# Output projection tile by tile, with the next norm, its turning and the router's logits inside

## The edit

The output projection goes tile by tile, both halves of the columns of a tile together, with both halves of `w_out` waited for ahead of it. After a tile's two sums ScalarE and VectorE norm it; TensorE turns it after the next tile's first half, and makes its logits after the next tile's second half, with the turned tokens held in TensorE and the router's weights moving. The logits come out with tokens on the partitions, so they aren't turned back. The first expert's row split goes from GpSimd to VectorE, behind two weight remainders that now wait for the gather. In the modulation at the start, the lower bounds and the norm's scale come after product 6 and the norm's tiles in pairs after products 7 to 9.

```diff
@@ dve_mod
-                if g == 1:
-                    norm_scale(dve, layer, 0)
-                if 3 <= g < 3 + NT:
-                    norm_tile(dve, layer, 0, g - 3)
+                if g == 6:
+                    lower_bounds()
+                    norm_scale(dve, layer)
+                if 7 <= g < 10:
+                    for i in (2 * g - 14, 2 * g - 13):
+                        norm_tile(dve, layer, i)
@@ pe_out
-            for g in range(2):
-                w = staged(pe, layer, len(GROUPS) + g)
-                for n, i in enumerate(outs):
-                    u = len(outs) * g + n
-                    if u >= 6:
-                        pe.wait_ge(wov.sem, wov.n(layer, u - 5))
+            pe.wait_ge(gbev.sem, gbev.n(layer, 4))
+            w = [staged(pe, layer, len(GROUPS) + g) for g in range(2)]
+
+            def turn_rows(n):
+
+                pe.wait_ge(normed.sem, normed.n(layer, NT + n + 1))
+                for f in range(KT):
+                    ins = nc.tensor.transpose(ps[:, 6 + f // 4, (f % 4) * P:(f % 4 + 1) * P],
+                                              xn2[:, outs[n], f * P:(f + 1) * P], ident)
+                    if f % 4 == 3:
+                        ins.then_inc(normT.sem, 1)
+
+            def logits(n):
+
+                pe.wait_ge(hT_a.sem, hT_a.n(layer, 4 + n + 1))
+                pe.wait_ge(hT_v.sem, hT_v.n(layer, 4 + n + 1))
+                i = outs[n]
+                for f in range(KT):
+                    ins = nc.tensor.matmul(ps[:, 4, i * NE:(i + 1) * NE], lhsT=hT2[:, f, :], rhs=rw[:, layer, f, :],
+                                           start=(f == 0), stop=(f == KT - 1))
+                if n == len(outs) - 1:
+                    ins.then_inc(logit.sem, 1)
+
+            for n, i in enumerate(outs):
+                for half in range(2):
+                    u = 2 * n + half
+                    if u >= 4:
+                        pe.wait_ge(wov.sem, wov.n(layer, u - 3))
                     for f in range(KT):
-                        ins = nc.tensor.matmul(ps[:, u % 6, :], lhsT=yT[:, f, i * P:(i + 1) * P], rhs=w[:, f, :],
+                        ins = nc.tensor.matmul(ps[:, u % 4, :], lhsT=yT[:, f, i * P:(i + 1) * P], rhs=w[half][:, f, :],
                                                start=(f == 0), stop=(f == KT - 1))
                     ins.then_inc(wo.sem, 1)
+                    if n:
+                        (turn_rows, logits)[half](n - 1)
...
+            turn_rows(len(outs) - 1)
+            logits(len(outs) - 1)
@@ act_out
+            for n, i in enumerate(outs):
+                act.wait_ge(wov.sem, wov.n(layer, 2 * n + 2))
+                nc.scalar.activation(xn2[:, i, :], x[:, i, :], ACT.Square, accum_out=ss[:, i:i + 1]).then_inc(sumsq.sem, 1)
+                act.wait_ge(rstd.sem, rstd.n(layer, 1 + n + 1))
+                link_act(nc.scalar.activation(rs[:, i:i + 1], ss2[:, i:i + 1], ACT.Ln))
+                nc.scalar.activation(rs[:, i:i + 1], rs[:, i:i + 1], ACT.Exp, scale=-0.5).then_inc(act_rs.sem, 1)
...
+                act.wait_ge(normT.sem, normT.n(layer, 8 + 2 * n + 1))
+                v = 1 if i < NT_CTX else 0
+                for f in range(4):
+                    ins = nc.scalar.activation(hT2[:, f, :], ps[:, 6, f * P:(f + 1) * P], ACT.Identity,
+                                               scale=modC[:, 3, f, v:v + 1], bias=modC[:, 2, f, v:v + 1])
+                ins.then_inc(hT_a.sem, 1)
@@ dve_experts
-            low(0, -2)
             dve_choose(dve, layer)
 
             dve.wait_ge(gath.sem, gath.n(layer, 16))
-            for p in range(-1, 2):
-                low(0, p)
+            low(0, -2)
+            low(0, -1)
+            dve.wait_ge(xe_a.sem, xe_a.n(layer, 1))
+            xs = (xsplit2 if folded(layer) else xsplit3)[0]
+            nc.vector.tensor_tensor(xs[:, :, 1, :], xe[:, :, 0:rows_e], xs[:, :, 0, :].bitcast(F32),
+                                    ALU.subtract).then_inc(xe_p.sem, 1)
+            low(0, 0)
+            low(0, 1)
@@ pool_program
                 for e in range(2):
-                    split_x(e)
+                    if e:
+                        split_x(e)
```

More of the change, by code:

```diff
@@ L316, in trunk_program @@
         hi = [share(f"hi{i}", at, 2 * FF) for i, at in enumerate((31616, 34432, X_AT, X_AT + 2 * FF))]
-        hT2 = view(11264, KT, TOK)
+        hT2 = view(16384, KT, P)
         xn2 = view(22528, NT, D)
@@ L323, in trunk_program @@
         weight = view(40608, CAP)
-        affT = view(41824, TOK)
         xtok = view(22528, D)
@@ L360, in trunk_program @@
         sumsq = sem("sumsq", 12)
-        rstd = sem("rstd", 2)
-        act_rs = sem("act_rs", 2)
+        rstd = sem("rstd", 1 + NT)
+        act_rs = sem("act_rs", 1 + NT)
         normed = sem("normed", 12)
-        normT = sem("normT", 16)
-        hT_a = sem("hT_a", 8)
-        hT_v = sem("hT_v", 8)
+        normT = sem("normT", 8 + 2 * NT)
+        hT_a = sem("hT_a", 4 + NT)
+        hT_v = sem("hT_v", 4 + NT)
         w_hi = sem("w_hi", len(GROUPS))
@@ L446, in trunk_program @@
         wov = sem("wov", 12)
-        logitT = sem("logitT", 1)
-        logitT_v = sem("logitT_v", 1)
         logit = sem("logit", 1)
@@ L666, in scalar_program @@
             for layer in range(DEPTH):
-                act_norm(act, layer, 0)
+                act_norm(act, layer)
                 act_proj(act, layer)
@@ L672, in scalar_program, with act_norm @@
                 act_out(act, layer)
-                act_norm(act, layer, 1)
                 act_experts(act, layer)
-        def act_norm(act, layer, which):
+        def act_norm(act, layer):
             act.wait_ge(s_in.sem, 16 * (N_IN - N_FIRST))
-            if which == 0 and layer:
+            if layer:
                 act.wait_ge(scat.sem, scat.n(layer - 1, 16 * NE))
@@ L685, in act_norm @@
                 act.wait_ge(x_in.sem, 48)
-            if which == 1:
-                act.wait_ge(x_in.sem, (32, 64)[layer])
-            outs = list(out_tiles(layer))
             for i in range(NT):
-                if which == 1 and i in outs:
-                    act.wait_ge(wov.sem, wov.n(layer, len(outs) + outs.index(i) + 1))
-                nc.scalar.activation((xn if which == 0 else xn2)[:, i, :], x[:, i, :], ACT.Square, accum_out=ss[:, i:i + 1]) \
+                nc.scalar.activation(xn[:, i, :], x[:, i, :], ACT.Square, accum_out=ss[:, i:i + 1]) \
                     .then_inc(sumsq.sem, 1)
[L695 to L699, removed]
+            act.wait_ge(rstd.sem, rstd.n(layer, 1))
             link_act(nc.scalar.activation(rs[:, 0:NT], ss2[:, 0:NT], ACT.Ln))
             nc.scalar.activation(rs[:, 0:NT], rs[:, 0:NT], ACT.Exp, scale=-0.5).then_inc(act_rs.sem, 1)
[L702 to L708, removed]
+            if layer == 0:
                 act.wait_ge(modmm.sem, modmm.n(layer, N_MOD - 2))
@@ L712, in act_norm @@
             for f in range(0, KT, 2):
-                act.wait_ge(normT.sem, normT.n(layer, 8 * which + f + 1))
+                act.wait_ge(normT.sem, normT.n(layer, f + 1))
                 if f == 0:
@@ L717, in act_norm @@
                 for v, (bank, c0, n) in enumerate(((b + 1, CTX, LAT), (b, 0, CTX))):
-                    ins = nc.scalar.activation((h_raw if which == 0 else hT2)[:, f, c0:c0 + n], ps[:, bank, 0:n], ACT.Identity,
-                                               scale=modC[:, 2 * which + 1, f, v:v + 1],
-                                               bias=modC[:, 2 * which, f, v:v + 1])
+                    ins = nc.scalar.activation(h_raw[:, f, c0:c0 + n], ps[:, bank, 0:n], ACT.Identity,
+                                               scale=modC[:, 1, f, v:v + 1], bias=modC[:, 0, f, v:v + 1])
                 ins.then_inc(hT_a.sem, 1)
[L722 to L726, removed]
+                for r in range(max(f - 1, 0), KT if f == KT - 2 else f + 1):
+                    evacuated = (hT_a, hT_v)[r % 2]
+                    act.wait_ge(evacuated.sem, evacuated.n(layer, r // 2 + 1))
+                    nc.scalar.activation(h_high[:, r, :], h_raw[:, r, :], ACT.Copy).then_inc(h_hi.sem, 1)
         def conv_from(layer, j):
@@ L785, in tensor_program @@
                 pe_mod(pe, layer)
-                pe_norm(pe, layer, 0)
+                pe_norm(pe, layer)
                 pe_proj(pe, layer)
@@ L791, in tensor_program @@
                 pe_out(pe, layer)
-                pe_norm(pe, layer, 1)
                 pe_experts(pe, layer)
@@ L818, in pe_mod, with pe_norm @@
             ins.then_inc(modT.sem, 1)
-        def pe_norm(pe, layer, which):
+        def pe_norm(pe, layer):
             for f in range(KT):
                 if f == 0:
-                    pe.wait_ge(normed.sem, normed.n(layer, 6 * which + 6))
+                    pe.wait_ge(normed.sem, normed.n(layer, 6))
                 if f >= 3:
                     evacuated = (hT_a, hT_v)[(f - 3) % 2]
```

(117 more changed lines are left out.)

## What the kernel has to compute

```python
x_lat = x_lat + m_lat[2] * y_lat                       # y_lat = concat(...) @ w_out
h = _modulate(x_lat, m_lat[3], m_lat[4])               # _rms(x) * (1 + scale) + shift
aff = softmax(einsum('btd,de->bte', h, router), axis=-1)
top_w, top_i = lax.top_k(swapaxes(aff, 1, 2), cap)     # cap = 2 * t // 16
xe = h[bidx, top_i]
a, u = xe @ w_gate, xe @ w_up                          # for each expert
y = (silu(a) * u) @ w_down * top_w[..., None]
x_lat = x_lat + m_lat[5] * zeros_like(h).at[bidx, top_i].add(y)
```

## The kernel as it stood

| what | value |
|---|---|
| time, median of 3 | 3553.85 us (3547.67 to 3556.19) |
| the profiled execution | 3541.28 us, its span 3539.5 us |
| granted TensorE clock, mean | 0.903 |
| busy PE / DVE / ACT | 85% / 65% / 51% |
| chain of waits: PE / DVE / ACT / issue / DMA | 58% / 14% / 11% / 8% / 7% |
| output projection on the chain (L1969) | 4.0% |
| wait for the first gather begins | 1077.49 us in layer 0, 2755.34 us in layer 1 |
| DMA between 24 and 61 us | 302 to 372 GB/s, share 0.90 to 1.10 |

### Profiler output for the unedited kernel

How to read it: one execution, slowest core, us unless ns; L and a number is a source line. 1 busy time by engine, 2 the same in 40 slices (tenths; PEclk the granted TensorE clock), 3 DMA queues, 4 the chain that set the end, 5 groups by cost and what they waited for, 6 DMA issues and landing times.

```text
span 3539.5 us, 61277 instructions
## 1 busy us (share of the span) xinstructions
PE 3000.9 (85%) x25061; PEld 2297.6 (65%) x25061; DVE 2305.4 (65%) x2959; ACT 1791.9 (51%) x2346; POOL 339.8 (10%) x100
## 2 busy tenths in 40 slices
PE   7999988877886999999995999777567688888887
PEld 1698867744434666676664898677453577666676
DVE  1263665577436788878885544655763788888887
ACT  1223531223124877777774334312332588888886
POOL 0000000000001221222110000000000123223221
PEclk9999988878897999999997999778569899999998
DMA  8212010122146899999994110000013699999996
GB/s 306 82 61 72 1 49 26 32 92 96 48 159 234 321 355 358 367 351 353 366 368 173 61 60 37 1 3 3 2 49 145 250 379 370 380 376 372 378 380 243
DMA packets 212697, 686.61 MB, mean 194 GB/s; under 512 B 16011, under 2 KB 74611, under 8 KB 212369
## 3 DMA queue, kind: packets, MB, share of 16 engines
q1 hardware_dynamic: 198020, 644.16, 48.1%
q0 software_dynamic: 6144, 20.98, 2.6%
q10 hardware_dynamic: 8335, 18.56, 1.4%
HBM read 662.62 MB, written 21.02 MB: 193 GB/s over the span
## 4 chain that ended last, share of the span: by engine, by line
PE 58%; DVE 14%; ACT 11%; issue 8%; DMA 7%; ACTq 1%; SPq 0%; POOL 0%; DVEq 0%
PE ps L870 11%; PE ps L2202 10%; PE ps L2172 8%; PE ps L1573 6%; PE ps L1969 4%; ACT hi L2280 4%; DMA gu<-in_moe_w_up 3%; PE ps L1202 3%; DVE gu_lo L2430 2%; ACT arena L2289 2%; DMA gu<-in_moe_w_gate 2%; PE ps L2210 2%; PE ps L809 2%; PE ps L1874 2%; PE ps L1895 1%
## 5 line engine op out<-in xcount | busy, mean ns | idle before, releaser
L2430 DVE TENSOR_TENSOR gu_lo<-gu,hi 128x2816 fp32r<-128x2816 f32 x256 | 783.1, 3090 | 227.7 <-ACT hi L2280 183.5
L2280 ACT ACTIVATE hi<-gu 128x2816 fp32r<-128x2816 f32 x256 | 644.0, 2551 | 165.5 <-DMA gu<-in_moe_w_up 128.2
L2172 PE MATMUL ps<-hi,xsplit 128*96 128x512 f32 (+3 forms) x2304 | 563.6, 390 | 44.2 <-DVE arena L2444 15.8
L2172 PEld LDWEIGHTS ps<-hi,xsplit 128*96 128x96 f32 (+1 forms) x2304 | 397.0, 177 | 159.3 <-ACT hi L2280 23.1
L2430 DVE TENSOR_TENSOR down_lo<-down,hi 128x1024 fp32r<-128x1024 f32 (+1 forms) x256 | 401.5, 1618 | 63.5 <-ACT hi L2280 63.4
L2172 PE MATMUL ps<-gu_lo,xsplit 128*96 128x512 f32 (+3 forms) x1536 | 387.6, 389 | 40.1 <-DVE gu_lo L2430 40.1
L2280 ACT ACTIVATE hi<-down 128x1024 fp32r<-128x1024 f32 (+1 forms) x256 | 343.3, 1379 | 124.4 <-PE ps L2202 124.4
L2172 PEld LDWEIGHTS ps<-gu_lo,xsplit 128*96 128x96 f32 (+1 forms) x1536 | 268.3, 181 | 132.7 <-DVE gu_lo L2430 72.2
L1573 PE MATMUL ps<-arena 64*64 64x64 f32 (+1 forms) x6080 | 206.2, 225 | 33.7 <-DVE arena L1306 21.4
L2510 POOL DMA_INDIRECT arena<-xn_rows,row_of x32 | 41.4, 1293 | 1924.6 <-DVE row_of L2423 1920.0
L1573 PEld LDWEIGHTS ps<-arena 64*64 64x64 f32 x6080 | 196.5, 137 | 42.3 <-DVE arena L1306 24.2
(11 more groups left out here) (319 smaller groups left out, 5069.9 us busy)
## 6 DMA issues: line engine op xcount, KB each, us to landing
gu<-in_moe_w_gate SPq DMA_DIRECT2D x256, 704.0 KB, 15.5
gu<-in_moe_w_up SPq DMA_DIRECT2D x256, 704.0 KB, 5.2
down<-in_moe_w_down SPq DMA_DIRECT2D x64, 2048.0 KB, 13.6
down<-in_moe_w_down SPq DMA_DIRECT2D x32, 1536.0 KB, 17.0
arena<-in_w_mod SPq DMA_DIRECT2D x12, 2048.0 KB, 11.6
arena<-in_w_in SPq DMA_DIRECT2D x22, 1024.0 KB, 5.2
arena<-in_w_mod SPq DMA_DIRECT2D x15, 1024.0 KB, 5.2
arena<-in_w_mod SPq DMA_DIRECT2D x18, 512.0 KB, 3.8
```

Source lines behind the costliest of these rows:

```text
L2172: ins = nc.tensor.matmul(ps[0:lhs.shape[1], 3 * m + b, 0:n], lhsT=lhs, rhs=w[:, c0 + 512 * b:c0 + 512 * b + n], start=(row == 0 and stage ...
L2280: nc.scalar.activation(hi_part(p, is_last), whole(p), ACT.Copy).then_inc(hi_a.sem, 1)
L2430: nc.vector.tensor_tensor(lo_part(p), whole(p), hi_part(p, is_last).bitcast(F32), ALU.subtract) \
```

## Forecast, written ahead of the run

The prediction took TensorE's waits for VectorE, the path to the first rows and an already full DMA as limits. Its terms, -9 - 2.5 - 4.7 - 3.3 + 4.5 = -15 us, gave 3539 us, range 3527 to 3550.

## Measured

Faster: a run takes 0.58% less time than it did.

| kernel | median, us | runs |
|---|---|---|
| before | 3547.45 (3540.22 to 3556.19) | 8 |
| changed | 3529.28 (3518.3 to 3534.55) | 8 |

The ratio is 0.9942, with a 95% interval of 0.9927 to 0.9957. On a time before of 3547 us that is 20.6 us less, between 15.3 and 25.9. The profiled execution of the changed kernel took 3531.72 us, its span 3529.9 us.

What follows compares the result with a forecast made beforehand.

Steps and rivals of the forecast that it cites:

- The start: Modulation products at the start: TensorE's idle 6.71 and 5.63 us waiting for VectorE were to shrink, gaining 9 us of 12.3.
- late loads: At the start: loads feeding the products ran at full DMA rate, so the third to fifth product may come late.
- The projection: Output projection tile by tile, up to the choosing: a gain of 2.5 us in layer 0 and 4.7 in layer 1.
- the other tiles' turning and logits: Instructions now between the projection's products: some 3.5 us a tile, 17.8 us for five tiles and 10.7 for three.
- one tile's tail: Behind the projection's last tile: one tile's eviction, norm, turning and logits stay, about 12 us.
- the gates' copy: In the output projection: the wait for this copy was to add 0.6 us.
- norm's chain: In the output projection: 6.6 us of norm work, to be hidden by the projection's 7.0 us a half tile.
- The split: First rows' split, GpSimd 4.21 us to VectorE about 0.9: layer 0 gains 3.3 us, layer 1 nothing, eaten by weight remainders.
- The down weights beside the stores and the first gather: Down loads right after the gate weights, on DMA already full: a charge of 2.5 us in layer 0, 2 in layer 1.
- the prediction's worst case: Stores land after the choosing, logits cost double and the start gains nothing: 3562 us; slower had a chance of 0.05.

## Review

### Why the prediction's sum came near, and where it failed

The main cause of the measured 20.6 us (15.3 to 25.9) is the start. With the start's part alone (the lower bounds, the norm's scale and the norm's tiles moved behind later products) the kernel took 0.9952 of its time, 17.0 us less (11.4 to 22.4). All of the change but the start was at 0.9967 (0.9954 to 0.998), 11.7 us less, so that next to the rest the start is worth 8.9 us. The traces lie between the two: with the new start the first projection began at 119.0 to 120.2 us in three executions, with the old one at 131.6 to 132.3 us in four, 11.4 to 13.3 us later. The output projection tile by tile, alone, was at 0.9993 (0.9981 to 1.0004), no clear difference: the longer waits for the first gather's rows (12.53 us instead of 4.91 in layer 0, 7.45 instead of 4.49 in layer 1), and 3.05 us a layer for a weight remainder ahead of the choosing, took back what it won.

1. *The start: 9 of 12.3 us of idle time were to be gained, the rest lost to late loads.* Right in mechanism, low in size: the first projection began 11.85 us earlier, at 120.15 instead of 132.00. Before, VectorE could not free the banks because it stood at the lower bounds' first instruction, which needs ScalarE's result:

```profile
37.09 0.16 DVE L913 TENSOR_TENSOR lbw<-lbw 128x4 f32<-128x4 f32 x1 [26.80 <-ACT lbw L665]
```

Its second stop, at the norm's scale, lasted until 60.31 us. The two waits of TensorE for VectorE, 6.71 and 5.63 us, became one of 4.08 us for a load, which is 8.3 us of idle time less, so the late loads cost what was feared. What was left out is that the products themselves went faster, all twelve in 87.4 us instead of 91.5. Of those 4 us, 0.5 are the first product's and 1.7 the second's, which ran at 7.0 us also in two executions with the old start. The other 1.9 us stood behind the idle times: the last ten products took 71.35 us instead of 73.27. Before, the granted clock was 0.82 from 39 to 54 us, 0.78 from 54 to 61 and 0.87 from 61 to 76; in the changed kernel it was 0.97, 1.00 and 1.00.

2. *The projection: the other tiles' turning and logits cost 3.5 us a tile, one tile's tail 12 us, so that 2.5 us are gained in layer 0 and 4.7 in layer 1.* The structure held, the terms were off. The 24 instructions of a tile, at the 0.13 us that the prediction took for each, are 3.1 us and not 3.5. In the stream of products they were faster still: a turning took 0.9 us and the logits 1.7, so 2.6 us a tile. Layer 0's projection grew by 12.8 us, five times that, and not by 17.8. The tail was 13.6 us. Up to the wait for the rows this gives 5.6 us in layer 0 (19.2 of tail, less 12.8 and 0.84 for the gates' copy) and 6.9 in layer 1 (106.0 to 98.3 us from the projection's start, less 0.84). No norm's chain held up TensorE, as foreseen.

3. *The split: 3.3 us in layer 0 and nothing in layer 1.* Right but for half a us: from the first rows' landing to the first expert product it went from 10.75 to 7.45 us in layer 0, and from 7.2 to 6.7 in layer 1. VectorE needed 0.97 us for it.

4. *The down weights beside the stores and the first gather: 2.5 us in layer 0 and 2 in layer 1.* This is the step that failed. The mechanism was named and its price taken far too low: the wait for the first rows grew from 4.9 to 15.0 us in layer 0 and from 4.5 to 7.6 in layer 1, together 13.2 us more, where 4.5 were charged. What the sum lacked is the store's landing after the choice, which stood only in the prediction's worst case. In layer 0 the choice was ready at 1061.18 us, but the gather started at 1068.91, when the store of the normed rows had landed; before, it started 0.3 us after the choice. That is 7.4 of the 10.1 us. The other 2.7 us are the gather's own, which took 6.9 us instead of 4.3. In layer 1 the choice released the gather, and there its own slowing is all of the 3.1 us. The gather's start and length in layer 1, in the changed kernel and then with the down weights held back:

```profile
2744.47 6.95 DMA arena<-xn_rows,row_of
```

```profile
2731.71 3.74 DMA arena<-xn_rows,row_of
```

So the charge of 2.5 and 2 us was near what the gather itself lost, and the store was put at nothing. The choosing was done 16.6 us earlier while the store was issued only 0.8 us earlier, and the store took 35.8 us instead of 23.9, since 5632 KB of down weights were released at the logits, right into it. With these loads alone moved behind the first gather, the store took 27.4 us, the wait was 5.06 us, and the kernel was at 0.9903 of the time before instead of 0.9942. As an estimate, 5632 KB at the 421 GB/s of the profile take the whole DMA for 13.7 us. The Trainium skill, in *DMA: Bandwidth & Descriptors* (section *Queues, rings and completion order*), says that each DMA engine goes round between the queues that have work for it, a packet at a time. The trace agrees: the store on ScalarE's queue took 8.4 us longer with the down weights under way on SyncE's queue than without them.

The steps' sum was 15 us, and the measured stages of the two profiles add up to 15.0 as well (11.85 us gained at the start, 2.0 lost in layer 0, 5.2 gained in layer 1), but that is luck: the errors cancel, 8.1 us too little for start and projection and 8.7 too little for the wait. The foretold time of 3539 us was also set from a median of three runs of the kernel before, 3553.85 us; eight runs put that kernel at 3547.45 us, 6.4 lower, and the changed one at 3529.28.

Open is the rest, some 5.6 us between the stages' sum and the comparison of times. A second profile of the kernel before, 5 us longer, brings the same sum to 18.1 us, within the interval, and the kernel before compared with itself was at 1.0004, so no hidden gain has to be assumed; nor is one excluded. The start alone (17.0 us) and all but the start (11.7 us) sum to more than the whole; their intervals are wide enough to hold that. The split with its moved weight remainders was never run alone. The step from the projection alone to the projection with the split and the moved remainders is 9.2 us by the times and 5.2 by the stages up to the first expert products (965.4 to 962.5 us in layer 0, 115.3 to 113.0 in layer 1), so its size stays uncertain by as much.

### What to carry to other kernels

When a stage is shortened, look for what its old end released. Here the end of the router's logits was the signal for 5632 KB of loads, and moving it up put them into the store that the next stage waits for. These loads were first needed some 80 us later; hung on the first gather's landing, they left the wait at 5.06 us instead of 15.0, and the whole took some 14 us less. And a small instruction with a late input, placed early in an engine's order, holds up whatever stands behind it: moving two such places, and the norm's tiles with them, brought 17.0 us alone, where the rebuilt projection alone, with its rows delayed, brought no clear gain.

### What the runs showed of the hardware

Idle times on TensorE cost more than their length here. Busy by stretch at the start, first of the kernel before, then of the changed one; the third figure from the end (PEclk) is the granted clock:

```profile
39.00:54.00 15.00, 14.86 (x29) 2.76 (x30) 0.59 (x1) 0.06 (x1) 0.00 (x0) 0.82 0.97 323
54.00:61.00 7.00, 1.58 (x4) 0.17 (x2) 0.69 (x3) 6.98 (x13) 0.00 (x0) 0.78 1.02 372
61.00:76.00 15.00, 14.79 (x31) 2.84 (x32) 2.75 (x5) 2.28 (x4) 0.00 (x0) 0.87 0.47 167
```

```profile
33.00:39.00 6.00, 4.14 (x5) 0.60 (x6) 0.00 (x0) 1.49 (x2) 0.00 (x0) 0.51 1.10 360
39.00:54.00 15.00, 15.00 (x35) 2.96 (x34) 1.36 (x2) 0.71 (x1) 0.00 (x0) 0.97 1.02 345
54.00:61.00 7.00, 7.00 (x18) 1.38 (x17) 0.68 (x1) 6.91 (x13) 0.00 (x0) 1.00 1.04 387
61.00:76.00 15.00, 15.00 (x36) 2.96 (x35) 2.48 (x11) 1.70 (x3) 0.00 (x0) 1.00 1.00 363
```

The kernel before had two idle times, 6.71 us ahead of 39.14 and 5.63 us ahead of 61.21; the changed one had a single idle time, 4.08 us ahead of 34.86. Behind each of the three the first weight loads stand 0.85 us apart and the later ones 0.43 us, which fits the two levels of the clock, 1.2 and 2.4 GHz. The same ten products took 73.27 us (16.43 and 56.84) with two such slow stretches and 71.35 us with one.

GpSimd's split depended on VectorE. GpSimd's timeline of the kernel before has the same instruction twice, once while VectorE finished the last of three large subtractions (until 1091.4) and once with VectorE idle:

```profile
1088.89 4.19 POOL L2518 TENSOR_TENSOR xsplit<-arena,xsplit 128x768 fp32r<-128x768 f32 x1 [9.74 <-ACT xsplit L2294]
...
1122.81 1.82 POOL L2518 TENSOR_TENSOR xsplit<-arena,xsplit 128x768 fp32r<-128x768 f32 x1 [28.62 <-ACT xsplit L2294]
```

The Trainium skill, in *SBUF — State Buffer* (section *Terms*), says of the ports that these two engines share that the loser "fully blocks". The trace agrees: the slow one ended 1.7 us after VectorE's subtraction, about the time that the undisturbed one takes.
